# A decoder step on eight cores: two more buffers for raw weights, over constants and decays, and later transposes in the last stage

## Chip, cores and metric

The kernel runs on the 8 NeuronCores of one Trainium2 chip. Every core runs the same program on its own slice of the tokens and reads all weights for itself; the cores exchange nothing. The metric is the device time of the slowest core in microseconds (us).

## What is computed

One layer of a hybrid decoder, in float32, for a prompt of 512 tokens and 8 sampled tokens with a past of 256 keys each:

```
h = RMSNorm(x);  z = h @ W_in                     # D = 2048 -> 7168: Qa, K, V (attention), Qr, F, I, G (recurrence)
o_att = differential attention over 8 heads (rotary, QK norm, causal, paged past)
o_rnn = HGRN2 gated recurrence over 8 heads, state 128 x 128, times silu(G)
x = x + concat(o_att, o_rnn) @ W_out              # 2048 -> 2048
x = x + (silu(conv3(h2 @ W_gate)) * (h2 @ W_up)) @ W_down      # h2 = RMSNorm(x), 2048 -> 5632 -> 2048
x = x + sigmoid(RMSNorm(x) @ W_ple_gate) * (p @ W_ple_proj)    # "ple", 2048 -> 2048 and 256 -> 2048
```

## The kernel before

**Work and weights.** A core owns 64 prompt tokens, 2 tokens of halo and 2 samples: 68 rows (`M`). Only for K, V, F and I does it compute all 512 positions of the window. Weights come in chunks of 512 rows by 512 columns, 1 MB in SBUF as 128 x 2048 float32. There are 224 chunks, numbered by `c`: 0 to 55 are `W_in` (46 to 51 are V 0 with two of G between, 52 to 55 are V 1), 56 to 71 `W_out`, 72 to 159 `W_gate` and `W_up` in 11 groups of eight, 160 to 203 `W_down` (four column groups of eleven), 204 to 223 ple (four groups of one half chunk of `W_ple_proj` and four of `W_ple_gate`).

**Each chunk takes four steps.** SyncE (SP) issues its DMA into a raw buffer (L518). ScalarE (ACT) rounds it to float32r, `w_hi` (`high`, a call of L853). VectorE (DVE) makes the remainder `w_lo = w_raw - w_hi` (`low`, L1161). TensorE (PE) multiplies: x_hi by w_hi and x_lo by w_hi (L718, L719), then x_hi by w_lo (L722): 12 matmuls for 68 rows, 48 for a whole window (L732, L733). A raw buffer is free again when `low` of its chunk is done (`lo_ready`). There are two pairs of w_hi and w_lo, and three from chunk 65 on.

**Raw buffers.** Three are kept for the whole run. Others lie over tensors that die when the mixers end, and each has in `RAW_SLOTS` the chunk from which it may be used: `fb`, three pairs `window 1` to `window 3` over the normalised input hT, and `fa`; eleven in all. `ring` gives each chunk, at build time, the free buffer that was used longest ago. What a first use waits for stands in `weights` (L497 to L518): fb for the recurrent product of the second head group (`or`, 1) and for the DMAs that write the recurrent states out; a window pair for the V 1 chunk that last reads its part of hT; fa for the mixed recurrent output (`rnn_mixed`). SP's queue is in order: a DMA that waits holds back all behind it.

**Order on the engines.** It is written out by hand: each engine walks the chunks, and tables say after which chunk a small task stands (`AFTER`: transposes, scores, states), and whether ACT and DVE take it ahead of their next conversion (`HASTE`). After the last chunk of a column group of `W_down` DVE adds the product to `x_mine` (L1322), PE transposes the new columns (`h3T`, a call of L551), and DVE writes them as `mixT_hi` and `mixT_lo` for the ple products. The root of the ple norm needs the sum of squares (`ple_sum`, L1395) and two ScalarE calls with a table load each (`inverse_root`). `x_mine` and `p_mine` are loaded by SP among the weights (L539, L540).

Of the kernel before, what the change touches and what calls it, by code (L numbers as in the profile page):

```python
# [23 lines left out]
P = 128  # L24
# [84 lines left out]

HASTE = [C_FFN - N_OUT + n + 1 for n in range(N_OUT)] + [C_DOWN + DOWN_CHUNKS * (n + 1) for n in range(N_OUT)]  # L110

# [13 lines left out]

RAW_SLOTS = [("kept", 0)] * 3 + [("fb", C_OUT - 5)] + [(f"window {i}", C_OUT - 3 + 3 * i) for i in (1, 2, 3) for _ in range(2)] + [("fa", C_OUT + 2)]
RAW_FROM = [c for _, c in RAW_SLOTS]
# [164 lines left out]
def program(nc, a, o):  # L292
    ctx, mix_ctx, late_ctx, first_ctx = ExitStack(), ExitStack(), ExitStack(), ExitStack()

# [13 lines left out]

    const = sb("const", [P, NCONST])
# [3 lines left out]
    rope_k = sb("rope_k", [P, 4, TILES, DK // 2])  # L313
    rope_q = sb("rope_q", [P, 4, DK // 2])
    stat = sb("stat", [P, 128])
# [6 lines left out]
    def K(name):  # L322
        at, w = _K[name]
        return const[:, at:at + w]

# [26 lines left out]
    f_smp = sb("f_smp", [P, 2, GH, SLOTS], F32, mix_ctx)  # L352
    o_rnn = sb("o_rnn", [M, HEADS * P], F32, mix_ctx)
    root_row = sb("root_row", [P, SEQ], F32, mix_ctx)
    mix_ctx.close()
# [29 lines left out]
    g_silu = gate_place[0:M, 0:HEADS * P]  # L385
    r_sq = fa_flat[0:M, HEADS * P:2 * HEADS * P]
    a_sq = past[0:M, 0, 0:COLS]
# [6 lines left out]

    mixT_hi = sb("mixT_hi", [P, KT, M], F32R, late_ctx)
    mixT_lo = sb("mixT_lo", [P, KT, M], F32R, late_ctx)
    pT_hi = sb("pT_hi", [P, PT, M], F32R, late_ctx)
# [27 lines left out]
    tap = sb("tap", [P, 2, CK, OWN], F32, late_ctx)  # L425
    w_raw += [fb[:, :, :]] + [w_window[x * (KT // CK - 1) + i] for i in range(KT // CK - 1) for x in range(2)] + [fa[:, :, :]]
    late_ctx.close()

    sb("before_xT", [P, at_tok], F32, first_ctx)
# [66 lines left out]
    def _(sync):  # L496
        def weights(c):  # L497

            s, use, last = RAW_RING[c]
            if last is not None:  # L500
                sync.wait_ge(lo_ready, last + 1)
            elif RAW_WHERE[s] == "fb":

                sync.wait_ge(b_full, task("or", NG - 1)[1])
                sync.wait_ge(flag("state_out"), 16 * STATE_DMAS * NG)
            elif RAW_WHERE[s] == "fa":

                sync.wait_ge(flag("rnn_mixed"), 1)
            elif RAW_WHERE[s] != "kept":

                sync.wait_ge(w_used, W_IN.index(("V", 1, int(RAW_WHERE[s][-1]) - 1)) + 1)
            if c == 0:
                h = CK * COLS // 2
                sync.dma_start(flat(raw(c), c)[:, 0:h], source(c)[:, 0:h]).then_inc(flag("first_half_in"), 16)
                columns_in(0, 1)
                sync.dma_start(flat(raw(c), c)[:, h:], source(c)[:, h:]).then_inc(landed[s], 16)
            else:
                sync.dma_start(flat(raw(c), c), source(c)).then_inc(landed[s], 16)  # L518
# [30 lines left out]
    def _(pe):  # L549
# [209 lines left out]
        def large(c, banks):  # L759
# [80 lines left out]
    def _(act):  # L840
# [134 lines left out]
        def later(c):  # L975
# [168 lines left out]
    def _(dve):  # L1144
# [181 lines left out]
        def later(c):  # L1326
# [59 lines left out]
            if c == end_of("G", NG - 1):  # L1386
# [25 lines left out]
        def small(what, *i):  # L1412
# [71 lines left out]
            elif what in ("h2T", "h3T"):  # L1484
# [32 lines left out]
    def _(pool):  # L1517
# [231 lines left out]
```

## Time and profile before

| | |
|---|---|
| time before, median of 3 runs | 1024.74 us (1020.17, 1024.74, 1115.37) |
| profiled execution | 1018.87 us |
| its span, slowest of 8 cores | 1017.1 us (all cores 1013.3 to 1017.1) |
| busy: PE, DVE, ACT, POOL | 975.1, 673.9, 608.6, 173.5 us |
| HBM read | 244.44 MB per core |

All times in the rows are us from the start of core 7's span, the slowest core. "SPq" is SyncE's queue. A row of the timeline has the start, the time from there to the end of the last merged instruction, engine, line, operation, names and count, and in brackets the idle time ahead of it and what ended that.

### The profile page before, as it was taken

How to read it: one execution, taken by the hardware profiler on the slowest of the kernel's cores; microseconds unless marked ns; L12 is line 12 of the kernel's file. 1: busy time of each engine (PE TensorE's matmuls, PEld its weight loads, DVE VectorE, ACT ScalarE, POOL GpSimd, SP SyncE). 2: the span in 40 equal slices, each digit the busy share in tenths (PEclk: the TensorE clock that was granted, in tenths of full speed). 3: DMA queues.
4: the chain of work that ended last, by engine and by line, in shares of the span. 5: the costliest groups of instructions: out<-in, count | busy, mean ns of one | idle time of the engine just before them, and what ended most of it. 6: DMA issues, size and time to landing. Idle time of an engine off the chain costs nothing.

```text
span 1017.1 us, 11212 instructions; the slowest of 8 cores (1013.3 to 1017.1 us)
## 1 busy us (share of the span) xinstructions
PE 975.1 (96%) x4536; PEld 656.1 (65%) x4536; DVE 673.9 (66%) x603; ACT 608.6 (60%) x571; POOL 173.5 (17%) x141
## 2 busy tenths in 40 slices
PE   5999999999999999999999999999999998998897
PEld 4877767677776777778765566666555554555554
DVE  4847265577353673514279899988777777778777
ACT  4664473654423653233467887788777776666684
POOL 0100505100000000000200166654343320000000
PEclk9999999999999999999999999999999999999999
DMA  9636535544333344066999999999999999999992
GB/s 284 201 125 211 191 132 186 172 145 146 124 125 113 125 127 143 29 212 203 276 285 332 344 343 334 339 343 341 332 343 343 333 341 340 347 336 340 342 321 102
DMA packets 37403, 247.93 MB, mean 244 GB/s; under 512 B 5197, under 2 KB 5537, under 8 KB 8868
## 3 DMA queue, kind: packets, MB, share of 16 engines
q1 hardware_dynamic: 33784, 238.71, 69.7%
q0 software_dynamic: 3568, 8.51, 3.1%
q8 instruction: 36, 0.59, 0.2%
q14 instruction: 15, 0.12, 0.1%
HBM read 244.44 MB, written 2.81 MB: 243 GB/s over the span
## 4 chain that ended last, share of the span: by engine, by line
PE 63%; DMA 24%; ACT 5%; DVE 4%; issue 3%; SPq 0%; ACTq 0%; DVEq 0%
PE product L732 27%; PE product L733 9%; DMA w_raw_window<-in_w_down 9%; PE product L722 7%; PE product L718 7%; PE product L719 7%; DMA w_raw_window<-in_w_up 6%; ACT w_hi L853 3%; DVE w_lo L1161 3%; DMA w_raw<-in_w_down 3%; DMA w_raw_window<-in_w_gate 3%; DMA w_raw_window<-in_w_ple_gate 3%; PE scratch L551 1%; DMA w_raw<-in_w_in 1%; PE scratch L587 1%
## 5 line engine op out<-in xcount | busy, mean ns | idle before, releaser
L1161 DVE TENSOR_TENSOR w_lo<-w_raw,w_hi 128x2048 fp32r<-128x2048 f32 (+1 forms) x99 | 227.2, 2302 | 162.9 <-ACT w_hi L853 162.5
L853 ACT ACTIVATE w_hi<-w_raw 128x2048 fp32r<-128x2048 f32 (+1 forms) x100 | 187.5, 1879 | 158.8 <-PE product L732 76.8
L1161 DVE TENSOR_TENSOR w_lo<-w_raw_window,w_hi 128x2048 fp32r<-128x2048 f32 x92 | 213.2, 2325 | 58.5 <-ACT w_hi L853 58.4
L853 ACT ACTIVATE w_hi<-w_raw_window 128x2048 fp32r<-128x2048 f32 x92 | 174.7, 1905 | 61.8 <-DMA w_raw_window<-in_w_down 25.3
L732 PE MATMUL product<-w_hi,hT_hi 128*128 128x512 f32 x384 | 154.5, 402 | 12.2 <-ACT w_hi L853 12.2
L732 PE MATMUL product<-w_hi,hT_lo 128*128 128x512 f32 x384 | 152.1, 396 | 0.0
L718 PE MATMUL product<-w_hi,h2T_hi 128*68 128x512 f32 x352 | 139.6, 396 | 1.0 <-ACT w_hi L853 0.7
L719 PE MATMUL product<-w_hi,h2T_lo 128*68 128x512 f32 x352 | 138.6, 394 | 0.0
L722 PE MATMUL product<-w_lo,h2T_hi 128*68 128x512 f32 x352 | 96.5, 396 | 2.8 <-DVE w_lo L1161 2.6
L732 PEld LDWEIGHTS product<-w_hi,hT_hi 128*128 128x128 f32 x384 | 72.9, 190 | 34.8 <-ACT w_hi L853 12.6
L732 PE MATMUL product<-w_lo,hT_hi 128*128 128x512 f32 x384 | 93.2, 395 | 0.0
L732 PEld LDWEIGHTS product<-w_hi,hT_lo 128*128 128x128 f32 x384 | 72.9, 190 | 16.8 <-issue 0.5
L732 PEld LDWEIGHTS product<-w_lo,hT_hi 128*128 128x128 f32 x384 | 72.1, 188 | 17.1
L722 PEld LDWEIGHTS product<-w_lo,h2T_hi 128*68 128x68 f32 x352 | 47.2, 138 | 40.4 <-DVE w_lo L1161 11.5
L718 PEld LDWEIGHTS product<-w_hi,h2T_hi 128*68 128x68 f32 x352 | 48.7, 138 | 34.4 <-issue 3.1
L718 PE MATMUL product<-w_hi,act_hi 128*68 128x512 f32 x176 | 70.1, 398 | 0.4 <-ACT w_hi L853 0.3
L719 PE MATMUL product<-w_hi,act_lo 128*68 128x512 f32 x176 | 70.1, 398 | 0.0
L719 PEld LDWEIGHTS product<-w_hi,h2T_lo 128*68 128x68 f32 x352 | 48.7, 138 | 29.5
L1161 DVE TENSOR_TENSOR w_lo<-fb,w_hi 128x2048 fp32r<-128x2048 f32 (+1 forms) x17 | 38.7, 2278 | 28.8 <-ACT w_hi L853 28.7
L718 PE MATMUL product<-w_hi,mixT_hi 128*68 128x512 f32 x128 | 51.5, 402 | 2.6 <-ACT w_hi L853 2.6
L733 PE MATMUL product<-hT_hi,w_hi 128*128 128x512 f32 x128 | 52.4, 409 | 0.0
L733 PE MATMUL product<-hT_lo,w_hi 128*128 128x512 f32 x128 | 51.4, 402 | 0.0
(257 smaller groups left out, 1323.7 us busy)
## 6 DMA issues: line engine op xcount, KB each, us to landing
w_raw<-in_w_in SPq DMA_DIRECT2D x53, 1024.0 KB, 4.9
w_raw_window<-in_w_gate SPq DMA_DIRECT2D x24, 1024.0 KB, 23.8
w_raw_window<-in_w_up SPq DMA_DIRECT2D x24, 1024.0 KB, 25.0
w_raw_window<-in_w_down SPq DMA_DIRECT2D x24, 1024.0 KB, 29.7
w_raw<-in_w_gate SPq DMA_DIRECT2D x12, 1024.0 KB, 22.3
w_raw<-in_w_up SPq DMA_DIRECT2D x12, 1024.0 KB, 24.0
w_raw<-in_w_down SPq DMA_DIRECT2D x12, 1024.0 KB, 29.6
w_raw_window<-in_w_out SPq DMA_DIRECT2D x10, 1024.0 KB, 9.1
```

Of the source, the lines that this page charges most:

```text
L551: return pe.transpose(out, in_, ident[0:n, 0:n])
L587: mm = pe.matmul(bank[0:M, :], qT[half, n, :], kT[half, n, :], start=True, stop=True)
L718: pe.matmul(bank[0:M, :], hi[:, at + k, :], w_h[:, k, :], start=first and k == 0, stop=False)
L719: pe.matmul(bank[0:M, :], lo[:, at + k, :], w_h[:, k, :], start=False, stop=False)
L722: mm = pe.matmul(bank[0:M, :], hi[:, at + k, :], w_l[:, k, :], start=False, stop=last and k == n - 1)
L732: return pe.matmul(banks[b][:, :], x[:, part], ws[:, k, :], start=first, stop=stop)
L733: return pe.matmul(banks[b][:, :], ws[:, k, part], x, start=first, stop=stop)
L853: return nc.scalar.activation(out, in_, f, **kw)
L1161: dve.tensor_tensor(flat(lo, c), flat(raw(c), c), flat(hi, c).bitcast(F32), ALU.subtract).then_inc(lo_ready, 1)
```

## The change

Two raw buffers are added, thirteen in all. `consts` lies over the part of the constants that only the mixers use (the masks and selectors) and over the rotary tables; `decay` lies over the decay factors of the recurrence. For that the constants are split into a small kept tensor and `more_const`, and `mixT` moves from the start of the late region to the place of the dead `qT`. `fa` waits for the last recurrent product (`or`, 1) and no longer for `rnn_mixed`; so that it may, the squares of the recurrent output (`r_sq`) go to `past`. The first uses have another order: decay, fa, consts, fb, then the windows. `x_mine` is loaded ahead of chunk 71 (it was 70). The transposes `h3T` stand two chunks later (the last one chunk later), their result goes to the dead `h2T`, and the ple sum and root stand after the second ple chunk: the sum came after the last chunk of `W_down`, the root with the first sigmoid.

```
-HASTE = [...] + [C_DOWN + DOWN_CHUNKS * (n + 1) for n in range(N_OUT)]
+HASTE = [...] + [C_DOWN + DOWN_CHUNKS * (n + 1) + (2 if n < N_OUT - 1 else 1) for n in range(N_OUT)]
...
-RAW_SLOTS = [("kept", 0)] * 3 + [("fb", C_OUT - 5)] + [(f"window {i}", C_OUT - 3 + 3 * i) for i in (1, 2, 3) for _ in range(2)] + [("fa", C_OUT + 2)]
+RAW_SLOTS = [("kept", 0)] * 3 + [("decay", C_OUT), ("fa", C_OUT), ("consts", C_OUT - 1), ("fb", C_OUT + 1)]
+RAW_SLOTS += [(f"window {i}", C_OUT - 2 + 3 * i) for i in (1, 2, 3) for _ in range(2)]
...
-    r_sq = fa_flat[0:M, HEADS * P:2 * HEADS * P]
+    r_sq = past[0:M, :, :].rearrange("p a b -> p (a b)")[:, 0:HEADS * P]
...
             elif RAW_WHERE[s] == "fa":
-                sync.wait_ge(flag("rnn_mixed"), 1)
+                sync.wait_ge(b_full, task("or", NG - 1)[1])
+            elif RAW_WHERE[s] == "decay":
+                sync.wait_ge(b_full, task("or", NG - 1)[1])
+                sync.wait_ge(*read("SF", NG - 1))
+            elif RAW_WHERE[s] == "consts":
+                sync.wait_ge(b_full, task("ib", NG - 1, SLOTS - 1)[1])
+                sync.wait_ge(*read("sw", HEADS - 1, 1))
+                sync.wait_ge(flag("k_roped"), NG)
+                sync.wait_ge(flag("q_roped"), NG)
...
-            if c == max(RAW_FROM) + 8:
+            if c == C_OUT + 15:
...
-                if n == 0:
-                    act.wait_ge(flag("ple_sum"), 1)
-                    inverse_root(ST_OUT + 9, 1, D, M, "ple_root")
                     act.wait_ge(flag("ple_root"), 1)
...
+            elif c == C_PLE + 1:
+                act.wait_ge(flag("ple_sum"), 1)
+                inverse_root(ST_OUT + 9, 1, D, M, "ple_root")
...
-            elif c in (C_FFN - 1, C_PLE - 1):
-                last = c == C_PLE - 1
+            elif c in (C_FFN - 1, C_PLE + 1):
+                last = c == C_PLE + 1
```

SyncE's queue before, from chunk 13 on; the second row is chunk 51, the next three 52 to 54, then 55, and from `w_raw_window<-in_w_out` on 56 and the rest of `W_out`:

```order
L518 DMA w_raw<-in_w_in 128x2048 [waits lo_ready] x38
L518 DMA fb<-in_w_in 128x2048 [waits state_out,scratch_full]
L518 DMA w_raw<-in_w_in 128x2048 [waits lo_ready] x3
L518 DMA fb<-in_w_in 128x2048 [waits lo_ready]
L518 DMA w_raw_window<-in_w_out 128x2048 [waits w_used] x2
L518 DMA fa<-in_w_out 128x2048 [waits rnn_mixed]
L518 DMA w_raw_window<-in_w_out 128x2048 [waits w_used] x2
L518 DMA w_raw<-in_w_out 128x2048 [waits lo_ready]
L518 DMA w_raw_window<-in_w_out 128x2048 [waits w_used] x2
L518 DMA w_raw<-in_w_out 128x2048 [waits lo_ready] x2
L518 DMA fb<-in_w_out 128x2048 [waits lo_ready]
```

The same place of the changed kernel; the first row ends with chunk 54, then come 55 (consts), 56 (decay), 57 (fa), 58 (fb), and 59 to 64 in the windows:

```order
L537 DMA w_raw<-in_w_in 128x2048 [waits lo_ready] x42
L537 DMA w_raw_consts<-in_w_in 128x2048 [waits k_roped,q_roped,scratch2_free,scratch_full]
L537 DMA w_raw_decay<-in_w_out 128x2048 [waits scratch1_free,scratch_full]
L537 DMA fa<-in_w_out 128x2048 [waits scratch_full]
L537 DMA fb<-in_w_out 128x2048 [waits state_out,scratch_full]
L537 DMA w_raw_window<-in_w_out 128x2048 [waits w_used] x6
L537 DMA w_raw<-in_w_out 128x2048 [waits lo_ready] x3
L537 DMA w_raw_consts<-in_w_out 128x2048 [waits lo_ready]
L537 DMA w_raw_decay<-in_w_out 128x2048 [waits lo_ready]
```

Chunks 51 to 54 now use the kept buffers, the state write-out is waited for only by chunk 58, and each window pair takes chunks three numbers higher than before (59 and 60 in window 1, which had 56 and 57).

ScalarE before, from the conversion of chunk 207 to that of chunk 212 (one row a conversion, the half chunk 209 has 1024 columns):

```order
L853 ACTIVATE w_hi<-w_raw 128x2048 [waits w_used,landed1]
L853 ACTIVATE w_hi<-w_raw 128x2048 [waits w_used,landed2]
L853 ACTIVATE w_hi<-fb 128x1024 [waits w_used,landed3]
L853 ACTIVATE w_hi<-w_raw_window 128x2048 [waits w_used,landed4]
L853 ACTIVATE w_hi<-w_raw_window 128x2048 [waits w_used,landed5]
L853 ACT_TABLE_LOAD
L853 ACTIVATE stat<-stat,const 68x1 [waits ple_sum]
L853 ACT_TABLE_LOAD
L853 ACTIVATE stat<-stat 68x1 [waits scalar_step]
L853 ACT_TABLE_LOAD [waits conv_out0,w_used]
L853 ACTIVATE g_nat<-product,stat 68x512 [waits ple_root]
L853 ACTIVATE w_hi<-fa 128x2048 [waits w_used,landed10]
```

The same stretch of the changed kernel, from chunk 207 on:

```order
L872 ACTIVATE w_hi<-w_raw_window 128x2048 [waits w_used,landed12]
L872 ACTIVATE w_hi<-w_raw 128x2048 [waits w_used,landed1]
L872 ACT_TABLE_LOAD
L872 ACTIVATE stat<-stat,const 68x1 [waits ple_sum]
L872 ACT_TABLE_LOAD
L872 ACTIVATE stat<-stat 68x1 [waits scalar_step]
L872 ACTIVATE w_hi<-w_raw 128x1024 [waits w_used,landed2]
L872 ACTIVATE w_hi<-w_raw 128x2048 [waits w_used,landed0]
L872 ACTIVATE w_hi<-w_raw_consts 128x2048 [waits w_used,landed5]
L872 ACT_TABLE_LOAD [waits conv_out0,w_used]
L872 ACTIVATE g_nat<-product,stat 68x512 [waits ple_root]
L872 ACTIVATE w_hi<-w_raw_decay 128x2048 [waits w_used,landed3]
```

The two calls of the root with their table loads stand three conversions earlier; the table load and the sigmoid that use it stay behind chunk 211.

## Rows read from the trace of the kernel before

**Rows 1.** The page: busy DMA engines and their rate in 40 equal slices.

```profile
DMA  9636535544333344066999999999999999999992
GB/s 284 201 125 211 191 132 186 172 145 146 124 125 113 125 127 143 29 212 203 276 285 332 344 343 334 339 343 341 332 343 343 333 341 340 347 336 340 342 321 102
```

**Rows 2.** Busy time by stretch: PE, PEld, DVE, ACT, POOL, PEclk, DMA share, GB/s.

```profile
407.00:440.00 33.00, 33.00 (x178) 25.46 (x176) 13.25 (x28) 6.48 (x7) 2.27 (x3) 1.00 0.08 24
...
460.00:465.40 5.40, 5.40 (x25) 4.39 (x24) 3.51 (x3) 3.48 (x5) 0.00 (x0) 1.00 0.00 0
...
476.60:487.70 11.10, 11.10 (x52) 8.73 (x54) 2.29 (x1) 1.92 (x1) 0.00 (x0) 1.00 0.89 285
487.70:505.40 17.70, 17.70 (x137) 14.71 (x138) 5.14 (x6) 8.98 (x13) 3.91 (x4) 1.00 0.89 272
...
560.00:674.00 114.00, 113.27 (x521) 68.51 (x520) 102.19 (x58) 93.95 (x91) 56.51 (x32) 1.00 1.00 340
674.00:950.00 276.00, 264.55 (x1150) 150.83 (x1149) 217.06 (x116) 193.73 (x153) 63.99 (x46) 0.99 0.99 340
...
990.00:1005.00 15.00, 15.00 (x66) 8.97 (x65) 13.16 (x9) 11.08 (x7) 0.53 (x1) 1.00 0.51 191
```

**Rows 3.** SyncE's queue: waits from 395 to 530 us, total, times, longest.

```profile
SPq L505 <- DMA out_rnn_smp<-fb: 37.9, 1, 37.9
SPq L518 <- PE product L732: 33.4, 3, 15.9
```

**Rows 4.** SyncE's queue: timeline of weight DMAs, 380 to 490 us.

```profile
380.04 15.19 SPq L518 DMA_DIRECT2D w_raw<-in_w_in  x3
439.77 0.33 SPq L518 DMA_DIRECT2D fb<-in_w_in  x1
...
465.44 0.80 SPq L518 DMA_DIRECT2D w_raw_window<-in_w_out  x2
...
476.59 0.80 SPq L518 DMA_DIRECT2D w_raw_window<-in_w_out  x2
477.43 0.43 SPq L518 DMA_DIRECT2D w_raw<-in_w_out  x1
487.72 1.74 SPq L518 DMA_DIRECT2D w_raw_window<-in_w_out  x2
```

**Rows 5.** The page: DMA issues, KB each, median us from issue to landing.

```profile
w_raw<-in_w_in SPq DMA_DIRECT2D x53, 1024.0 KB, 4.9
...
w_raw_window<-in_w_down SPq DMA_DIRECT2D x24, 1024.0 KB, 29.7
```

**Rows 6.** DVE: the remainders of chunks 48, 50 and 51.

```profile
408.98 2.29 DVE L1161 TENSOR_TENSOR w_lo<-w_raw,w_hi 128x2048 fp32r<-128x2048 f32 x1 [3.40 <-ACT w_hi L853]
...
427.57 2.28 DVE L1161 TENSOR_TENSOR w_lo<-w_raw,w_hi 128x2048 fp32r<-128x2048 f32 x1
...
446.92 2.29 DVE L1161 TENSOR_TENSOR w_lo<-fb,w_hi 128x2048 fp32r<-128x2048 f32 x1 [15.44 <-ACT w_hi L853]
```

**Rows 7.** PE line 551 from 850 us on (16 transposes h3T): idle time until, times.

```profile
  DVE x_mine L1322: 8.5, 4
```

**Rows 8.** ACT: timeline of the last stage.

```profile
973.56 1.28 ACT L853 ACT_TABLE_LOAD   x1
...
978.56 1.90 ACT L853 ACTIVATE w_hi<-fa 128x2048 fp32r<-128x2048 f32 x1
...
990.01 1.92 ACT L853 ACTIVATE w_hi<-w_raw_window 128x2048 fp32r<-128x2048 f32 x1 [0.69 <-DMA w_raw_window<-in_w_ple_gate]
...
1005.12 1.92 ACT L853 ACTIVATE w_hi<-fa 128x2048 fp32r<-128x2048 f32 x1 [0.57 <-DMA fa<-in_w_ple_gate]
1011.94 0.68 ACT L853 ACTIVATE g_nat<-product,stat 68x512 f32<-68x512 f32 x1 [4.89 <-PE product L722]
```

**Rows 9.** DVE: timeline of the last two remainders.

```profile
1005.66 2.28 DVE L1161 TENSOR_TENSOR w_lo<-w_raw_window,w_hi 128x2048 fp32r<-128x2048 f32 x1
1007.86 2.28 DVE L1161 TENSOR_TENSOR w_lo<-fa,w_hi 128x2048 fp32r<-128x2048 f32 x1
```

More of the change, by code:

```diff
@@ L107, in scratch_first @@
     return c + 1 in WINDOW or c in HASTE
-HASTE = [C_FFN - N_OUT + n + 1 for n in range(N_OUT)] + [C_DOWN + DOWN_CHUNKS * (n + 1) for n in range(N_OUT)]
+HASTE = [C_FFN - N_OUT + n + 1 for n in range(N_OUT)] + [C_DOWN + DOWN_CHUNKS * (n + 1) + (2 if n < N_OUT - 1 else 1) for n in range(N_OUT)]
 def before_own(c):
@@ L292, in program @@
 def program(nc, a, o):
-    ctx, mix_ctx, late_ctx, first_ctx = ExitStack(), ExitStack(), ExitStack(), ExitStack()
+    ctx, mix_ctx, late_ctx, first_ctx, early_ctx, turned_ctx = [ExitStack() for _ in range(6)]
     words = {}
@@ L306, in flag @@
         return S[name]
-    const = sb("const", [P, NCONST])
+    more_const = sb("more_const", [P, NCONST - FEW], F32, early_ctx)
+    rope_k = sb("rope_k", [P, 4, TILES, DK // 2], F32, early_ctx)
+    rope_q = sb("rope_q", [P, 4, DK // 2], F32, early_ctx)
+    early_ctx.close()
+    w_consts = sb("w_raw_consts", [P, CK, COLS])
+    const = sb("const", [P, FEW])
     vecs = sb("vecs", [P, NVECS])
@@ L312, in program @@
     rows = sb("rows", [P, NROWS])
-    rope_k = sb("rope_k", [P, 4, TILES, DK // 2])
-    rope_q = sb("rope_q", [P, 4, DK // 2])
     stat = sb("stat", [P, 128])
@@ L323, in K @@
         at, w = _K[name]
-        return const[:, at:at + w]
+        return const[:, at:at + w] if at < FEW else more_const[:, at - FEW:at - FEW + w]
     def vec(at, n=1):
@@ L346, in program @@
     pages = sb("pages", [P, PG, COLS], F32, mix_ctx)
+    at_qT = words[mix_ctx]
     qT = sb("qT", [P, HEADS, M], F32, mix_ctx)
@@ L352, in program @@
     f_smp = sb("f_smp", [P, 2, GH, SLOTS], F32, mix_ctx)
+    root_row = sb("root_row", [P, SEQ], F32, mix_ctx)
     o_rnn = sb("o_rnn", [M, HEADS * P], F32, mix_ctx)
-    root_row = sb("root_row", [P, SEQ], F32, mix_ctx)
     mix_ctx.close()
@@ L392, in skip @@
         sb(f"kept_to_{to}", [P, to - words[late_ctx]], F32, late_ctx)
-    mixT_hi = sb("mixT_hi", [P, KT, M], F32R, late_ctx)
-    mixT_lo = sb("mixT_lo", [P, KT, M], F32R, late_ctx)
+    w_decay = sb("w_raw_decay", [P, CK, COLS], F32, late_ctx)
     pT_hi = sb("pT_hi", [P, PT, M], F32R, late_ctx)
@@ L425, in program @@
     tap = sb("tap", [P, 2, CK, OWN], F32, late_ctx)
-    w_raw += [fb[:, :, :]] + [w_window[x * (KT // CK - 1) + i] for i in range(KT // CK - 1) for x in range(2)] + [fa[:, :, :]]
+    w_raw += [w_decay, fa[:, :, :], w_consts, fb[:, :, :]] + [w_window[x * (KT // CK - 1) + i] for i in range(KT // CK - 1) for x in range(2)]
     late_ctx.close()
+    sb("kept_to_qT", [P, at_qT], F32, turned_ctx)
+    mixT_hi = sb("mixT_hi", [P, KT, M], F32R, turned_ctx)
+    mixT_lo = sb("mixT_lo", [P, KT, M], F32R, turned_ctx)
+    turned_ctx.close()
     sb("before_xT", [P, at_tok], F32, first_ctx)
@@ L531, in _ @@
             if c == end_of("K", 1):
-                sync.dma_start(const[:, FEW:], a["consts"][:, FEW:]).then_inc(flag("more_const_in"), 16)
+                sync.dma_start(more_const[:, :], a["consts"][:, FEW:]).then_inc(flag("more_const_in"), 16)
                 sync.dma_start(conv_old[:, :, :, :].rearrange("p f s w -> p (f s w)"), a["conv_old"]).then_inc(flag("conv_old_in"), 16)
-            if c == max(RAW_FROM) + 8:
+            if c == C_OUT + 15:
                 sync.wait_ge(w_used, C_OUT)
@@ L801, in large @@
                         pe.wait_ge(flag("hT_again"), N_OUT + x)
-                    rows_chunk(c, banks[0], mixT_hi, mixT_lo, x == 1, x == IN_CHUNKS, (x - 1) * CK)
+                    rows_chunk(c, banks[0], h2T_hi, h2T_lo, x == 1, x == IN_CHUNKS, (x - 1) * CK)
             return banks
@@ L1492, in small @@
                 dve.tensor_tensor(hx[:, :, :], bank[:, 0:CK * M].rearrange("p (k t) -> p k t", k=CK), spread(norm, P, CK, M), ALU.mult).then_inc(free, 1)
-                hi, lo = [y[:, n * CK:(n + 1) * CK, :] for y in ((mixT_hi, mixT_lo) if second else (h2T_hi, h2T_lo))]
+                hi, lo = [y[:, n * CK:(n + 1) * CK, :] for y in (h2T_hi, h2T_lo)]
                 dve.wait_ge(*read(what, n))
@@ L1560, in _ @@
         pool.wait_ge(flag(f"xT_in{IN_CHUNKS - 1}"), 16)
-        pool.dma_start(const[:, 0:FEW], a["consts"][:, 0:FEW]).then_inc(flag("const_in"), 16)
+        pool.dma_start(const[:, :], a["consts"][:, 0:FEW]).then_inc(flag("const_in"), 16)
         pool.dma_start(trig_in, a["trig"]).then_inc(flag("small_in"), 16)
```

## Prediction

> **What bounds the kernel now.** I read first the 40 slices of the page, then busy time by stretch, then the waits and the timeline of SyncE's queue, last the end of the run on ACT and DVE. The slices [rows 1] show two halves. In the first the DMA engines are half idle; slice 17 (407 to 432 us) moves 29 GB/s. From slice 20 on they are at nine tenths or more, and from 22 to 38 at 332 to 347 GB/s. By stretch [rows 2] the same: a share of 0.08 from 407 to 440 us, nothing from 460 to 465, 0.89 up to 505, then 0.99 to 1.00 at 340 GB/s from 560 to 950. PE is busy in all of the first stretches (33.00 of 33.00 us, 11.10 of 11.10), and idle for 11.5 of 276 us from 674 to 950: there it waits for weights. A weight DMA lands 4.9 us after its issue in W_in, and 29.7 us after it in W_down [rows 5]: in the second half several chunks always queue. So up to about 560 us the mixers on PE set the pace, later the stream of weights does, and to the end: the last two conversions that still wait, at 990.01 and 1005.12 us, are released by a DMA [rows 8].
>
> A stream that is full from 488 to 1005 us ends earlier only if fewer bytes are left when it becomes full, or if its rate rises. A chunk is 128 x 2048 x 4 bytes, 1.049 MB; at 340 GB/s it takes 3.08 us.
>
> **What stands in SyncE's queue before the stream is full.** Chunks 48 to 50 go out from 380.0 to 395.2 us. Chunk 51 then waits 37.9 us for the states to be written out of fb, to 439.77 [rows 3, 4]; 52 to 55 stand behind it. Three waits for PE follow, 33.4 us in all: the window pairs are released at 465.4, 476.6 and 487.7 us. At 476.6 to 477.9 three chunks go out (59 to 61), so that from 487.7 on chunk 62 is the next. Three chunks take 9.2 us, and the engines end them about when the next pair is released.
>
> **The two buffers.** Chunks 51, 52 and 53 now wait only for the remainders of 48, 49 and 50, of which the first ends at 411.3 and the last at 429.9 us [rows 6]. They load while the engines are idle. Chunk 54 waits for the remainder of 51, which before waited for its DMA and ended at 449.2; that is its latest time now. The added waits of consts, decay and fa (`ib`, `sw`, `or`, `SF`) all belong to work ahead of the write-out that ended at 439.77, so they are over when chunks 55 to 58 reach the head of the queue. Five chunks, 54 to 58, are thus out by about 450 and landed by 450 + 5 x 3.08 = 465.4 us. What is queued behind them is window 1, and that isn't released before 465.4: PE is busy throughout and its order there is the same, so the three releases don't move. Two chunks go out at each: 59 and 60, 61 and 62, and from 487.7 on chunk 63 is the next. The lead at the moment when the stream becomes full is therefore **one chunk**, not two and not the 40 us of idle engines: of the three chunks loaded early, the windows give two back, since no kept buffer comes between them any more, and the engines idle some 3 us ahead of 487.7.
>
> From there on 64 to 68 follow at once (their buffers' last chunks 52 to 55 are converted, 69 waits for the remainder of 56). That is enough queued work to stay full. So the gain is 1 x 3.08 = 3.1 us. The bounds are 0 (the lead is given back) and 6.2 us (both buffers become lead); I take 3.1, which the queue gives.
>
> The Trainium skill (HBM Reference, Specifications) puts the share of a core at about 358 GB/s when both cores of a memory domain stream. The 340 of [rows 2] is 95% of it, so by the page the stream waits for memory, not for buffers. If it did wait for buffers, the sum by the page's figure could shrink by 5% of the stream; it stays out of my sum.
>
> **Moves that cost no instruction.** `mixT`, the squares and the result of `h3T` change their place only. `x_mine` goes out one chunk later, 3.1 us at most; it is read first when the product of chunk 68 is added, and there PE, not the stream, sets the pace: nothing.
>
> **Transposes.** PE stands 8.5 us in all at four places until DVE has added the product to `x_mine` [rows 7]. Two chunks later the sum is there, so these stalls go. What is late next is the weights: a PE that comes earlier waits for `w_hi`. The stream is the cover, so I count nothing; without it the gain would be 8.5 us.
>
> **The ple root.** On ACT it holds the conversions back from 973.56 to 978.56, 5.0 us, and the loss is made good by 990.01, where a conversion waits for its DMA again [rows 8]. Now two of three table loads and the two calls come three conversions earlier, but ACT waits there for `ple_sum`, behind a remainder of 2.3 us on DVE; behind ACT stand the conversions of 209 and 210, behind these PE. That is again about 5 us, 14 chunks ahead of the end, and covered in the same way; if it were not, 5 us would be lost.
>
> **The end.** The last conversion ends at 1005.12 + 1.92 = 1007.04, its remainder begins at 1007.86, because DVE was at that of the chunk before [rows 8, 9]. Of these 0.8 us, which an earlier PE and root may give back, I take half: 0.4 (0 to 0.8).
>
> **Sum**, against the profiled execution of 1018.87 us (span 1017.1 and 1.8 around it): 1018.87 - 3.1 - 0.4 = 1015.4. The runs shown begin 1.3 us above that execution, and their median lies 5.9 above it. I add 1.3: **1016.7 us**.
>
> **Rivals.**
> 1. *Nothing comes of it.* The stream becomes full where it did, or the lead is lost to the 3 us of idle engines before 487.7. For it: the releases of the windows are untouched. Against: at 487.7 one buffer less is to be filled. 1018.87 + 1.3 = 1020.2 us.
> 2. *The deeper queue raises the rate.* The best slice has 347 GB/s. If all of 560 to 990 us ran so, 430 x (1 - 340/347) = 8.7 us would go too: 1008.0 us. Against: shares of 0.99 to 1.00 leave no idle engine to fill.
> 3. *Slower: a few late DMA engines end later.* From 990 to 1005 us the share is 0.51 at 191 GB/s [rows 2]: many engines are done while the others hold the last chunks; 15 x (1 - 191/340) = 6.6 us go there. The stream ends with its latest engine. Two more buffers may let the early engines run two chunks further ahead of it, so that it comes off worse in the shared rate, up to 2 x 3.08 = 6.2 us later. It decides once the lag grows by more than 3.5/3.08, 1.1 chunks. At the end: 1018.87 - 3.5 + 6.2 + 1.3 = 1022.9 us. Against: before, too, chunks queue for 29.7 us, so buffers don't limit the early engines there. The Trainium skill (DMA: Bandwidth & Descriptors, "Why a DMA increments its semaphore by 16 and not by 1") names a source of such a lag: a DMA of SP uses the largest number of engines up to 16 that divides its rows. By that rule `x_mine`, 68 rows, would load on 4 of them. The half share of the last 15 us agrees; no row says which engines they are. `x_mine` is the same in both kernels.
>
> **How the numbers follow.** Forecast 0.60, nothing 0.20, higher rate 0.08, late engines 0.12. The forecast's own range is 1012 to 1021 (0 to 6.2 us for the lead, a few us between runs). The rivals lie at 1008 and 1022.9, runs of one kernel lay 4.6 us apart (1020.17, 1024.74): 1008 to 1025. A measurement of this kernel tells about 2%, 20 us, from no change; no case reaches that: removing all waits for weights would give PE's idle time, 11.5 us in the long stretch and a few more. Within 2%: 0.95; 0.02 and 0.03 are left to what I don't see.
>
> **What would show it.** Right: three weight DMAs between 407 and 435 us; five by 450; pairs at 465.4, 476.6 and 487.7, the last being 63 and 64; DMA share near 1 from 490 on at 340 GB/s; the last conversion released by its DMA 3 us earlier; no waits of the transposes for `x_mine`. Wrong: window releases that move, a rate other than 340, or an end set by ACT or DVE and not by a DMA.

## The result and the profile after

The changed kernel took 1014.50 us (median of 17 runs, from 1013.58), the kernel before 1024.74 us (median of 17 runs). Some executions of either kernel fall into a slower state (up to 1115 us before, 1069 us after), so the ratio is taken from the fast ones alone: 0.9928, 95% interval 0.9908 to 0.9947, or 7.4 us (5.4 to 9.4). Measured beside the kernel before on two chips, in the experiments below, it gained 0.53% and 0.43%. The profiled executions are 4.2 us apart: 1014.64 after, 1018.87 before.

The slices of the slowest core after (core 5; before it was core 7) answer to [rows 1]. Slice 17, which moved 29 GB/s, moves 104. The 18th falls from 212 to 157, the 20th from 276 to 239, where the engines work at seven tenths in place of nine. From the 22nd to the 38th slice they are at nine tenths or more in both, and the last one moves 130 in place of 102.

```profile
DMA  9636545443424244356799999999999999999993
GB/s 283 205 125 205 196 136 171 165 162 132 146 104 135 103 147 146 104 157 223 239 293 342 345 343 325 343 345 335 335 343 343 330 343 344 328 345 345 344 311 130
```

Busy time by stretch, the columns of [rows 2]. The DMA engines now work ahead of 440 us (share 0.36, before 0.08) and between 460 and 465 us (0.71, before 0.00), and are less busy from 476.6 to 487.7 (0.59, before 0.89). The long stretches have the same 339 to 340 GB/s, and PE is busy 269.5 of 276 us in place of 264.55.

```profile
407.00:440.00 33.00, 33.00 (x177) 25.46 (x177) 13.25 (x28) 6.48 (x7) 2.27 (x3) 1.00 0.36 120
460.00:465.40 5.40, 5.40 (x25) 4.39 (x24) 3.51 (x3) 3.45 (x5) 0.00 (x0) 1.00 0.71 275
476.60:487.70 11.10, 11.10 (x52) 8.76 (x54) 2.29 (x1) 1.92 (x1) 0.00 (x0) 1.00 0.59 190
...
560.00:674.00 114.00, 113.25 (x522) 68.49 (x520) 102.23 (x58) 93.93 (x91) 56.62 (x32) 1.00 1.00 340
674.00:950.00 276.00, 269.50 (x1170) 151.73 (x1169) 221.51 (x118) 195.94 (x155) 66.12 (x46) 1.00 1.00 339
```

SyncE's waits from 395 to 530 us, beside [rows 3]: the wait for the states in `fb` is gone; what it waits for now are the remainders, which are the queue's normal limit, and PE's three releases of the windows.

```profile
SPq L537 <- DVE w_lo L1181: 80.8, 10, 16.1
SPq L537 <- PE product L751: 37.7, 3, 17.0
```

SyncE's timeline, beside [rows 4], start and length first. Three weight DMAs from 411.26 us on, five from 444.78 to 447.89, then the six windows:

```profile
411.26 18.90 SPq L537 DMA_DIRECT2D w_raw<-in_w_in  x3
...
445.29 0.33 SPq L537 DMA_DIRECT2D w_raw_consts<-in_w_in  x1
445.72 0.37 SPq L537 DMA_DIRECT2D w_raw_decay<-in_w_out  x1
446.14 1.63 SPq L537 DMA_DIRECT2D fa<-in_w_out  x1
447.89 0.49 SPq L537 DMA_DIRECT2D fb<-in_w_out  x1
465.41 23.08 SPq L537 DMA_DIRECT2D w_raw_window<-in_w_out  x6
488.53 2.78 SPq L537 DMA_DIRECT2D w_raw<-in_w_out  x3
```

All waits of PE from 850 to 1010 us follow: none is for `x_mine`, where [rows 7] had 8.5 us. PE waits for weights instead.

```profile
PE product L741 <- DVE w_lo L1181: 4.5, 17, 0.5
PE product L737 <- ACT w_hi L872: 3.0, 4, 1.8
```

ACT at the moved ple root and at the end, beside [rows 8]. The root holds conversions back from 959.85 (the end of the one begun at 957.93) to 964.68 us, 4.8 us in place of 5.0. The last conversion is still released by its DMA, at 1001.02 in place of 1005.12 us, and the last sigmoid comes 6.86 us behind it (before 6.82).

```profile
957.93 1.92 ACT L872 ACTIVATE w_hi<-w_raw 128x2048 fp32r<-128x2048 f32 x1 [0.76 <-DMA w_raw<-in_w_ple_gate]
959.87 1.28 ACT L872 ACT_TABLE_LOAD   x1
962.96 0.29 ACT L872 ACTIVATE stat<-stat,const 68x1 f32<-68x1 f32 x1 [1.81 <-DVE stat L1415]
963.27 1.28 ACT L872 ACT_TABLE_LOAD   x1
964.57 0.20 ACT L872 ACTIVATE stat<-stat 68x1 f32<-68x1 f32 x1
964.68 2.85 ACT L872 ACTIVATE w_hi<-w_raw 128x1024 fp32r<-128x1024 f32 x2
...
1001.02 1.92 ACT L872 ACTIVATE w_hi<-w_raw 128x2048 fp32r<-128x2048 f32 x1 [0.54 <-DMA w_raw<-in_w_ple_gate]
1007.88 0.68 ACT L872 ACTIVATE g_nat<-product,stat 68x512 f32<-68x512 f32 x1 [4.95 <-PE product L741]
```

So the steps on the list of what would show it right are there, on this core, but for one: the stream is not at 340 GB/s from 490 us on. On core 5 the stretch from 487.7 to 505.4 us has a share of 0.83 and 250 GB/s (core 7 before: 0.89 and 272), and from 490 to 531 us both have 291 to 292. The full rate comes at 531 us. The question left was how much each part brings, and why the gain was larger than the sum.

### The profile page after: what moved, and what is told of

The parts are those of the page before. It is cut to its first block, busy times and chain, and to the rows that moved or that the text cites. A ratio compares the mean times of both kernels' runs of the same rounds, so it can differ in the third digit from the quotient of the medians.

```text
span 1012.8 us, 11215 instructions; the slowest of 8 cores (1006.3 to 1012.8 us)
## 1 busy us (share of the span) xinstructions
PE 976.2 (96%) x4536; PEld 652.3 (64%) x4536; DVE 675.0 (67%) x603; ACT 608.0 (60%) x571; POOL 175.8 (17%) x141
## 4 chain that ended last, share of the span: by engine, by line
PE 50%; DMA 27%; ACT 9%; POOL 6%; issue 4%; DVE 4%; SPq 0%; ACTq 0%; DVEq 0%
PE product L751 27%; DMA w_raw<-in_w_down 10%; PE product L752 9%; ACT w_hi L872 6%; DMA w_raw_consts<-in_w_gate 3%; DMA w_raw<-in_w_up 3%; DMA w_raw_decay<-in_w_up 3%; PE product L741 3%; DMA w_raw<-in_w_ple_gate 3%; DMA w_raw_window<-in_w_ple_gate 3%; DVE w_lo L1181 3%; PE product L737 3%; PE product L738 3%; POOL tap L1645 1%; POOL conv L1646 1%
## 5 line engine op out<-in xcount | busy, mean ns | idle before, releaser
L1181 DVE TENSOR_TENSOR w_lo<-w_raw,w_hi 128x2048 fp32r<-128x2048 f32 x94 | 216.1, 2309 | 182.0 <-ACT w_hi L872 181.8
L872 ACT ACTIVATE w_hi<-w_raw 128x2048 fp32r<-128x2048 f32 (+1 forms) x95 | 178.7, 1886 | 154.7 <-PE product L751 81.5
L1181 DVE TENSOR_TENSOR w_lo<-w_raw_window,w_hi 128x2048 fp32r<-128x2048 f32 (+1 forms) x78 | 178.8, 2306 | 39.6 <-ACT w_hi L872 39.4
L872 ACT ACTIVATE w_hi<-w_raw_window 128x2048 fp32r<-128x2048 f32 (+1 forms) x78 | 147.0, 1893 | 54.6 <-DMA w_raw_window<-in_w_down 22.4
L737 PE MATMUL product<-w_hi,h2T_hi 128*68 128x512 f32 x416 | 164.8, 396 | 1.2 <-ACT w_hi L872 1.1
L738 PE MATMUL product<-w_hi,h2T_lo 128*68 128x512 f32 x416 | 163.9, 394 | 0.0
L741 PE MATMUL product<-w_lo,h2T_hi 128*68 128x512 f32 x416 | 114.3, 396 | 3.3 <-DVE w_lo L1181 3.0
L737 PEld LDWEIGHTS product<-w_hi,h2T_hi 128*68 128x68 f32 x416 | 57.5, 138 | 40.6 <-ACT w_hi L872 2.7
L738 PEld LDWEIGHTS product<-w_hi,h2T_lo 128*68 128x68 f32 x416 | 57.5, 138 | 35.5
L741 PE MATMUL product<-w_lo,act_hi 128*68 128x512 f32 x176 | 49.4, 402 | 4.4 <-DVE w_lo L1181 3.8
```

Of the source, the lines that this page charges most:

```text
L737: pe.matmul(bank[0:M, :], hi[:, at + k, :], w_h[:, k, :], start=first and k == 0, stop=False)
L738: pe.matmul(bank[0:M, :], lo[:, at + k, :], w_h[:, k, :], start=False, stop=False)
L741: mm = pe.matmul(bank[0:M, :], hi[:, at + k, :], w_l[:, k, :], start=False, stop=last and k == n - 1)
L872: return nc.scalar.activation(out, in_, f, **kw)
L1181: dve.tensor_tensor(flat(lo, c), flat(raw(c), c), flat(hi, c).bitcast(F32), ALU.subtract).then_inc(lo_ready, 1)
```

## The experiments

Each kernel has a profile, and the times are compared with the kernel before, run between them on the same chip. There were three chips: one for the first four kernels, one for the next four, one for the last four. The number that turned out to matter is the amount moved between 407 and 600 us: the GB/s that the busy time by stretch gives for 407:600 on each core, its mean over the eight cores, times 193 us. In the tables, "last" is the start of the last conversion on ACT, mean of the eight cores. In the first two profiles the amount is 48.0 MB before and 50.3 MB after, and "last" 1003.7 and 997.8 us.

### First chip: parts apart, and two attempts at more

**Buffers only.** The changed kernel with transposes, sum and root where they were:

```diff
-HASTE = [...] + [C_DOWN + DOWN_CHUNKS * (n + 1) + (2 if n < N_OUT - 1 else 1) for n in range(N_OUT)]
+HASTE = [...] + [C_DOWN + DOWN_CHUNKS * (n + 1) for n in range(N_OUT)]
...
-            elif c in (C_FFN - 1, C_PLE + 1):
+            elif c in (C_FFN - 1, C_PLE - 1):
```

> The changed kernel with its thirteen buffers, but the transposes h3T and the ple sum and root where they stood before. Theory 1 (the buffers give the gain, as a lead of the weight stream): nearly all of the gain stays, 1014 to 1018 us, ratio to the kernel before 0.991 to 0.997; the last conversion is released by its DMA at 1001 +- 2 us, and the transposes wait 8 us in all for x_mine as before. Theory 2 (the moved transposes and root give it, by fewer PE stalls and fewer stretches at the lower granted clock): 1018 us or more, ratio 0.997 to 1.002.

**Moves only.** The kernel before with these lines the other way round.

> The kernel before with eleven buffers, and only the moves of the transposes h3T, the ple sum and the root. Theory 1: 1019 to 1024 us, ratio 0.997 to 1.001, the last conversion released by its DMA at 1004 +- 2 us, no waits of the transposes for x_mine all the same. Theory 2: 1014 to 1018 us, ratio 0.991 to 0.996.

**Windows later.** The changed kernel, with the six window buffers joining at later chunks, so that kept buffers come between their pairs:

```diff
-RAW_SLOTS += [(f"window {i}", C_OUT - 2 + 3 * i) for i in (1, 2, 3) for _ in range(2)]
+RAW_SLOTS += [(f"window {i}", C_OUT + 2 + 3 * i) for i in (1, 2, 3) for _ in range(2)]
```

> The changed kernel with each window pair first used four chunks later (61, 64 and 67 for 57, 60 and 63), so that kept buffers and consts, which are free by 456 to 481 us, are refilled ahead of the windows in SyncE's queue. Theory 1 (the lead is limited to one chunk because the in-order queue stands at a window release while other buffers are free): chunks 59 to 68 fill the idle time before 488 us, the lead when the stream becomes full for good (about 531 us) grows by 3 to 4 chunks, 1003 to 1008 us, ratio 0.981 to 0.987. Rival (the lead is limited by the number of buffers alone, or the stream gives it back): no change to the changed kernel, 1013 to 1017 us, ratio 0.990 to 0.996.

**x_mine in 64 and 4 rows.** The changed kernel, with the loads of `x_mine` and `p_mine` split, and their readers waiting for 32:

```diff
-                sync.dma_start(x_mine[:, :], a["x_mine"]).then_inc(flag("x_mine_in"), 16)
...
+                for part in (slice(0, 64), slice(64, M)):
+                    sync.dma_start(x_mine[part, :], a["x_mine"][part, :]).then_inc(flag("x_mine_in"), 16)
```

> The changed kernel with the loads of x_mine and p_mine (68 rows each) split into 64 and 4 rows. Theory (a few late DMA engines end the stream, because the 68 rows load on few engines, and the lag lasts to the end): the rate of 220 to 230 GB/s around 525 us and the half share of the last 15 us go, 1008 to 1012 us, ratio 0.985 to 0.990. Rival (the lag has another cause, or the total of the stream counts alone): within 1 us of the changed kernel, ratio 0.991 to 0.995, and the share in the last 10 us of the stream stays near 0.5.

| kernel | MB, 407 to 600 | last, us | time, us | ratio (interval) |
|---|---|---|---|---|
| buffers only | 49.7 | 1002.1 | 1021.21 | 0.9975 (0.9945 to 1.0005) |
| moves only | 47.9 | 1008.9 | 1023.87 | 0.9995 (0.9978 to 1.0012) |
| windows later | 50.3 | 998.2 | 1014.82 | 0.9904 (0.9880 to 0.9928) |
| x_mine 64 + 4 | 50.0 | 998.5 | 1016.72 | 0.9908 (0.9877 to 0.9940) |

The moves alone are worth nothing that these runs can measure. The buffers alone seemed to keep a third of the gain, which pointed to an interplay: moves that pay only once the buffers are there. The traces spoke against it. The programs of buffers only and of the changed kernel are the same up to chunk 170, and their conversions were apart already ahead of that (chunk 140 at 750.0 and 747.4 us, mean of the cores), while from chunk 193 to the last they took 86.5 and 86.3 us. What differed were the bytes at 600 us, 49.7 against 50.3 MB, and the stream's rate from 600 to 900 us, 336.6 GB/s against 338.5; the four kernels of this chip have 336.0 to 337.5. By these, 1.6 and 1.7 us, the last conversions would be 3.3 us apart; they are 4.3. A chip's rate can't explain the ratio, since the kernel before ran on the same chip as buffers only, and the changed kernel wasn't run on this one. The ratio's interval, 0.9945 to 1.0005, is too wide to tell a third of the gain from most of it.

Later windows brought much less than was expected of them. SyncE reaches chunk 63 near 470 us, some 16 us earlier, but then all 13 buffers are full. In core 5's busy time by stretch the share falls to 0.46 from 497 to 505 us, and the amount at 600 us is again the 50.3 MB of the changed kernel's first profile (its two later ones, below, have 49.6 and 49.8):

```profile
487.00:497.00 10.00, 10.00 (x93) 8.45 (x84) 1.47 (x3) 3.99 (x8) 3.90 (x4) 1.00 0.95 266
497.00:505.00 8.00, 8.00 (x36) 6.23 (x35) 3.67 (x3) 5.84 (x8) 0.00 (x0) 1.00 0.46 135
407.00:600.00 193.00, 190.98 (x995) 133.98 (x994) 114.11 (x99) 107.75 (x101) 25.68 (x23) 1.00 0.81 261
```

The split of `x_mine` shows in the stretch from 490 to 531 us: 310 GB/s, mean of the eight cores, where buffers only had 293. Five cores gain, to 317 to 324; the other three stay at 290 to 298. Core 7 of the split kernel, then of buffers only:

```profile
490.00:531.00 41.00, 40.00 (x243) 27.81 (x242) 20.86 (x15) 26.39 (x26) 6.79 (x8) 1.00 1.01 317
```

```profile
490.00:531.00 41.00, 40.00 (x241) 27.69 (x240) 21.22 (x15) 26.37 (x26) 6.44 (x8) 1.00 1.01 288
```

At 600 us only 0.3 MB of it is left. The half-idle stretch at the end of the run shrinks but stays, so it doesn't come from that load alone: in the 15 us ahead of the last conversion the share is 0.67 and the rate 232 GB/s, mean of the eight cores, where buffers only had 0.53 and 193. That is 0.6 MB more, or 1.7 us. Windows later has 0.66 and 242 there, with `x_mine` whole. The Trainium skill (DMA: Bandwidth & Descriptors, "Why a DMA increments its semaphore by 16 and not by 1") has the number of engines follow from the rows, and by that 64 rows load on 16 engines and 68 on four; the higher rate of five cores agrees; no row says how many engines a load used.

### Second chip: do the moves matter behind the buffers?

Four kernels side by side: the kernel before (for its profile), the changed kernel, buffers only once more, and buffers with the moved transposes, whose sum and root stand where they were before:

```diff
+                    act.wait_ge(flag("ple_sum"), 1)
+                    inverse_root(ST_OUT + 9, 1, D, M, "ple_root")
                     act.wait_ge(flag("ple_root"), 1)
...
-            elif c == C_PLE + 1:
-                act.wait_ge(flag("ple_sum"), 1)
-                inverse_root(ST_OUT + 9, 1, D, M, "ple_root")
...
-            elif c in (C_FFN - 1, C_PLE + 1):
+            elif c in (C_FFN - 1, C_PLE - 1):
```

> The kernel before, unchanged, for a profile on the same chip as the next three runs. In the first profiles the weight stream from 600 us to 900 us ran at 339 GB/s per core before the change and at 337 GB/s in the kernel with only the buffers, on another chip: 0.7% of some 400 us, 2.7 us. Theory A (the gain is stream lead alone, and what separated the buffers-only kernel from the changed one was the rate that its chip gave): on one chip all four kernels stream at one rate, within 1 GB/s, and this one has moved 48.0 MB between 407 and 600 us. Theory B (the moves matter once the buffers are there): the rates agree as well, and the last conversions differ between the next three runs.

> The changed kernel, unchanged, on the same chip as the kernel before, buffers only, and buffers with the transposes. Both theories: 50.2 MB between 407 and 600 us, 2.2 MB or 6.5 us at 338 GB/s more than before, and a time 0.6% to 0.9% under before, 1014 to 1018 us. If this chip gives before and after the same rate and the gain is under 3 us, the lead is not what the time hangs on.

> Buffers only, a second time, now beside the changed kernel on one chip. Theory A: within 2 us of the changed kernel. Theory B: 4 to 7 us longer than the changed kernel, with the last conversions later by that and the difference arising behind chunk 179, where the programs part.

> Buffers and moved transposes, with the second sum of squares and the ple root where they were before. Theory A: within 2 us of the changed kernel. Theory B: if the transposes carry the difference (8.5 us of idle TensorE and up to four stretches at 1.2 GHz behind it), this one is within 2 us of the changed kernel and buffers-only is not; if the root carries it (5.0 us of idle TensorE near the end), this one lies with buffers-only, 4 to 7 us over the changed kernel.

| kernel | MB, 407 to 600 | last, us | time, us | ratio (interval) |
|---|---|---|---|---|
| before | 47.5 | 1007.5 | 1026.12 in the profile; median of 17 runs 1023.57 | |
| changed | 49.6 | 1002.1 | 1018.58 | 0.9947 (0.9932 to 0.9961) |
| buffers only | 49.7 | 1001.2 | 1018.72 | 0.9956 (0.9941 to 0.9971) |
| buffers and transposes | 49.5 | 1003.3 | 1021.49 | 0.9976 (0.9965 to 0.9987) |

Theory A holds for the first three, though the changed kernel itself stayed a little under what was expected of it (0.53% for 0.6 to 0.9%, 49.6 MB for 50.2). The interplay falls: on one chip buffers only is as fast as the whole change within the intervals, with the old waits in it. PE of buffers only on core 0, from 850 to 1010 us:

```profile
PE scratch L570 <- DVE x_mine L1341: 8.5, 4, 2.9
PE product L737 <- ACT w_hi L872: 3.0, 1, 3.0
```

All 8.5 us are there, and in the mean of the cores the last conversion comes no later. What the moves do give is behind the last conversion: from its start to PE's end the changed kernel took 6.8 us, mean of eight cores, buffers only 7.6. In all 14 profiles it is 7.2 us or more with the old root (five of them) and 6.8 or less with the new one.

Theory A missed the fourth: 2.9 us over the changed kernel. In the mean of the cores the profile has 1.2 us of this at the last conversion and 0.8 behind it; the slowest cores of the two profiles end within 0.4 us. The 0.8 is the old root's, as in buffers only. With 49.5 MB it was 0.1 MB behind at 600 us, 0.4 us. The rest stays open.

### Third chip: is it early bytes or a deeper queue?

**One buffer of the two.** The buffer over the decays is left out, 12 in all; `fb` and the windows join one chunk earlier, so that no chunk is left without a buffer:

```diff
-RAW_SLOTS = [("kept", 0)] * 3 + [("decay", C_OUT), ("fa", C_OUT), ("consts", C_OUT - 1), ("fb", C_OUT + 1)]
-RAW_SLOTS += [(f"window {i}", C_OUT - 2 + 3 * i) for i in (1, 2, 3) for _ in range(2)]
+RAW_SLOTS = [("kept", 0)] * 3 + [("fa", C_OUT), ("consts", C_OUT - 1), ("fb", C_OUT)]
+RAW_SLOTS += [(f"window {i}", C_OUT - 3 + 3 * i) for i in (1, 2, 3) for _ in range(2)]
...
```

> The changed kernel with 12 raw buffers in place of 13 (the one over the decays is left out). Theory L (each buffer that is free before the stream is full, near 490 us, lets one chunk of 1.049 MB more be moved, and the end comes earlier by the bytes so gained): half of the lead, 1.0 to 1.1 MB more than before between 407 and 600 us in place of 2.0 to 2.2, and half of the gain, 2 to 4 us under before. Theory D (what counts is the depth of the queue while the stream is full, or the moved waits for fa and fb): the gain does not halve; under 1.5 us with 12 buffers if the depth has to pass a point, or as large as with 13.

**Both, but late.**

```diff
-RAW_SLOTS = [("kept", 0)] * 3 + [("decay", C_OUT), ("fa", C_OUT), ("consts", C_OUT - 1), ("fb", C_OUT + 1)]
-RAW_SLOTS += [(f"window {i}", C_OUT - 2 + 3 * i) for i in (1, 2, 3) for _ in range(2)]
+RAW_SLOTS = [("kept", 0)] * 3 + [("decay", C_OUT + 24), ("fa", C_OUT + 2), ("consts", C_OUT + 25), ("fb", C_OUT - 5)]
+RAW_SLOTS += [(f"window {i}", C_OUT - 3 + 3 * i) for i in (1, 2, 3) for _ in range(2)]
```

> The changed kernel with all 13 buffers, but the two new ones join at chunks 80 and 81, near 540 us, when the stream is full already, and the others take their first chunks in the order of the kernel before. Theory L: no early bytes, so 47.5 to 48.3 MB between 407 and 600 us and a time within 2 us of before. Theory D: the same depth from 540 us on, so the gain of the changed kernel or most of it, 4 to 6 us under before, with the rate between 531 and 600 us at 343 GB/s in place of 332 to 337.

**Later windows and the split of x_mine together**, from the two diffs above.

> The changed kernel with the raw buffers over the windows handed out at later chunks and the loads of x_mine and p_mine split into 64 and 4 rows, together. Theory L: the bytes moved by 600 us set the end. Apart they had 50.3 and 50.0 MB between 407 and 600 us, against 49.5 to 50.2 of the changed kernel and of buffers alone; together 50.3 to 51.0 MB, and a time 0 to 3 us under the changed kernel. Rival: the lead is capped by the 13 buffers, whatever is done before 600 us, and the time is that of the changed kernel within 1 us.

**The changed kernel again.**

> The changed kernel, unchanged, beside the three above on one chip: 0.4% to 0.8% under before (it was 0.72% and 0.53% on two chips), 4 to 8 us, with 49.6 to 50.2 MB moved between 407 and 600 us. Theory L puts the one-buffer kernel half way between this one and before; theory D puts the late-joining one here.

| kernel | MB, 407 to 600 | last, us | time, us | ratio (interval) |
|---|---|---|---|---|
| one buffer | 49.2 | 1002.3 | 1020.46 | 0.9983 (0.9970 to 0.9996) |
| both, late | 48.4 | 1003.9 | 1019.85 | 0.9990 (0.9981 to 0.9999) |
| windows later, x_mine 64 + 4 | 50.6 | 995.8 | 1012.04 | 0.9893 (0.9852 to 0.9934) |
| changed | 49.8 | 1000.4 | 1017.14 | 0.9957 (0.9932 to 0.9982) |

Theory L holds against theory D. With the same 13 buffers, joined at 545.70 and 546.30 us in core 2's timeline, when the stream is full, 0.10% (0.01 to 0.19) is left of the gain. SyncE's queue of that kernel, the wait for `fb` at its old place:

```profile
438.80 0.33 SPq L537 DMA_DIRECT2D fb<-in_w_in  x1
439.17 2.89 SPq L537 DMA_DIRECT2D w_raw<-in_w_in  x3
...
545.70 0.42 SPq L537 DMA_DIRECT2D w_raw_decay<-in_w_gate  x1
546.30 0.60 SPq L537 DMA_DIRECT2D w_raw_consts<-in_w_gate  x1
```

One buffer gave 1.7 us (0.4 to 3.1), less than half of the changed kernel's 4.4, just under the 2 to 4 us that were expected; its 49.2 MB would have let one hope for more. But in this profile its windows were released early, the third pair at 485.8 us in the mean of the cores, against 486.9 in the changed kernel beside it and 487.5 and 488.3 in the two profiles of before. At equal release (by the line worked out below) it has some 0.6 MB more than the kernels without the new buffers. Its interval and that of the changed kernel are too wide to say that the second buffer brings more than the first. No run has the new order of the first uses with eleven buffers, so what the order gives without a buffer isn't measured.

The two later edits together beat both kernels: by the ratio 10.9 us under before (6.7 to 15.1), and 5.1 us under the changed kernel on the same chip, more than the 3 us expected at most. 0.8 MB more at 600 us is 2.5 us; the last conversions are 4.6 us earlier. The 2.1 us between them come with a fuller end: in the 15 us ahead of the last conversion the cores stream at 261 GB/s in the mean, against 209 in the changed kernel, 0.8 MB or 2.3 us.

Within one run the cores follow the same rule. On the second chip the changed kernel's core 4 and core 5 have the same program. Core 4, by stretch:

```profile
407.00:600.00 193.00, 191.01 (x995) 133.85 (x995) 114.75 (x99) 107.75 (x101) 25.70 (x23) 1.00 0.78 263
...
600.00:900.00 300.00, 294.47 (x1306) 170.41 (x1304) 250.25 (x130) 223.50 (x195) 106.18 (x68) 1.00 1.00 337
```

and core 5:

```profile
407.00:600.00 193.00, 191.01 (x992) 134.50 (x989) 110.69 (x100) 105.59 (x102) 24.64 (x21) 1.00 0.75 249
...
600.00:900.00 300.00, 293.94 (x1302) 169.19 (x1301) 247.94 (x129) 225.29 (x196) 103.02 (x70) 1.00 1.00 337
```

14 GB/s over 193 us are 2.7 MB, 8.0 us at 337 GB/s; their last conversions begin at 998.86 and 1005.85 us, 7.0 apart. Over all 14 profiles, 112 cores, the start of the last conversion falls by 3.1 us for each MB moved in that stretch (correlation -0.88); 1 MB at 337 GB/s takes 3.0 us.

## Why the prediction was right, and where its sum was short

- **What bounds the kernel.** Right for the long stretch, too early at its start: the stream was taken as full from 488 us on, and it has 291 to 292 GB/s until 531 us in both kernels. From 600 to 900 us every one of the 14 profiles streams at 336 to 339 GB/s, mean of its cores, whatever was changed. The end follows in the main from the bytes moved before that; the stretch that is half idle at the end adds to it. The Trainium skill (HBM Reference, Specifications) has about 358 GB/s for a core when both of a domain stream; the rows have 94 to 95% of that, in all of them.
- **SyncE's queue.** Right on the slowest core: three chunks early, five by 448 us, pairs at the windows' three releases, the third at 487.7.
- **The lead.** Here the sum was short. "**one chunk**, not two" was 1.05 MB; the difference of the means is 2.2 MB between 407 and 600 us on the first pair, 2.1 on the second chip. The sum was worked out on one core and up to 487.7 us. On cores with equal releases it was about right that far. Core 7 before and core 5 after:

```profile
407.00:490.00 83.00, 83.00 (x435) 65.11 (x434) 29.56 (x38) 25.84 (x27) 4.12 (x6) 1.00 0.48 154
...
531.00:600.00 69.00, 67.88 (x317) 40.74 (x316) 62.45 (x46) 55.63 (x50) 14.32 (x9) 1.00 0.99 336
```

```profile
407.00:490.00 83.00, 83.00 (x434) 65.10 (x434) 29.59 (x38) 25.71 (x27) 4.15 (x6) 1.00 0.50 164
...
531.00:600.00 69.00, 67.82 (x317) 40.77 (x316) 62.50 (x46) 55.67 (x49) 14.33 (x9) 1.00 1.00 343
```

  10 GB/s over 83 us are 0.83 MB. Then come 7 GB/s over the 69 us from 531 on, 0.48 MB, that the sum didn't have. In the means of the eight cores this stretch has 341 to 344 GB/s in all kernels that take the new buffers early and keep the windows' order with `x_mine` whole, 332 to 337 in the two of before, the moves only and the late join. The rest, 0.7 MB of the mean by 490 us, lies on cores whose windows were released earlier, the third pair at 484.7 to 485.0 us on three of them. The prediction took one core's releases for all. But the releases are not shown to be the buffers' work: their mean is 487.5 us in the profile before and 486.1, 487.6 and 486.9 in the three of the changed kernel. So the profiles were set side by side at equal release: a straight line through the third releases and the amounts of 72 cores (before twice and the moves only; the changed kernel three times, buffers only twice, buffers and transposes) has 0.47 MB less for each us of later release, and 1.6 MB more with the buffers, give or take 0.2. The first pair by itself gives 1.5 MB, the second chip 1.8. That is one and a half chunks, 4.8 us at 337 GB/s.
- **The range of that term.** The bounds, 0 and 6.2 us, hold the 4.8 us, half way between one buffer and both. The means taken as they stand, 2.1 to 2.2 MB or 6.1 to 6.6 us, lie at the upper bound, with the earlier releases in them. The choice inside the range failed, not the bounds.
- **Moves at nothing.** Right for the transposes and the root: nothing measurable alone (0.9995, 0.9978 to 1.0012) or on top of the buffers (0.9947 against 0.9956). The stream covers their waits: buffers only has all 8.5 us of them, and its last conversions are no later. That the transposes' waits go and the root keeps its 5 us was right as well. Transposes without the root were not foreseen.
- **The end, 0.4 us of 0 to 0.8.** Right in size, by other cores than the one that was read: in the mean of the cores the time from the last conversion to PE's end fell from 7.2 to 6.8 us on the first pair and on the second chip, and on the two slowest cores of the first pair not at all (6.8 us). That the size agrees is luck in part.
- **Rival 1, nothing:** fell, three ratios lie below 1. **Rival 2, a higher rate:** fell for the long stretch; a piece of it was true from 531 to 600 us. **Rival 3, late engines:** not seen as a loss: the 15 us ahead of the last conversion have 209 GB/s in the mean of the cores before and 211 after, so the lag didn't grow. It is in every profile. The split of `x_mine` and the later windows make it smaller (232, 242, both 261); the cause of the rest stays open.
- **The time.** 1016.7 forecast, 1014.5 measured. Two misses went against each other, which is luck: 3.5 us were summed for 7.4 (5.4 to 9.4), and the base, 1020.2 us after the best run shown, lies 1.7 us under the 1021.9 that the ratio gives for the kernel before. The second and third chip gave 5.4 and 4.4 us, nearer to the 4.8 that the lead is worth at equal release. Two profiles of the kernel before differ in rate by 0.6% (339.2 and 337.2 GB/s), so that kernels are best compared on one chip.

## What to carry to other kernels

When a stream fills the memory's rate to the end, count the bytes that are moved before it becomes full, on every core and up to where the rate is steady; each MB there was worth its time at that rate, and waits of other engines behind that point were worth next to nothing here. A buffer that is free before that point is worth what it loads early, and the same buffers joined later gave 0.10% here. Compare such counts at equal releases of the buffers, which differ between profiles of one kernel. Two parts of a change that were measured on different chips, with intervals as wide as the effect, should not be subtracted from each other; measured side by side, an interplay that seemed to be there was gone.

## What the hardware showed unexpectedly

Which core of the changed kernel ended last on the second chip goes back to stretches more than 700 us earlier, in which the granted clock falls to 1.2 GHz on some cores. The two cores above run the same program, and PE was busy 6.68 of 8.00 us on both just ahead of such a stretch; on one core the clock fell, on the other it stayed at 2.4 GHz. Core 4, then core 5:

```profile
255.00:263.00 8.00, 6.68 (x49) 5.15 (x48) 3.58 (x6) 7.54 (x12) 0.82 (x1) 1.00 0.39 133
263.00:269.80 6.80, 6.80 (x31) 5.55 (x30) 3.43 (x6) 0.00 (x0) 0.77 (x1) 1.00 0.66 229
```

```profile
255.00:263.00 8.00, 6.68 (x43) 4.74 (x41) 2.29 (x1) 6.88 (x11) 0.00 (x0) 1.00 0.33 117
263.00:269.80 6.80, 6.80 (x25) 5.34 (x25) 4.72 (x10) 2.11 (x2) 1.59 (x2) 0.51 0.48 169
```

Core 5 had another 3.4 us at that level at 137 us; in the 3.00 us ahead of it PE had been busy 1.89 us, on core 4 2.87. 10.2 us at half the clock are some 5.1 us of work; core 5 issued its last pair of windows from 491.4 us on, core 4 from 485.8, and the later core has the fewer bytes at 600 us. In the kernel before on the same chip cores 2 and 4 were the latest, at 491.7 and 491.8 us, and core 4 had the longest span. Late in the run no cost of such stretches can be seen: buffers only has them behind the transposes' waits (0.54 on core 3 from 853.5 to 860 us, where the changed kernel has 1.00), and its last conversions were no later.

```profile
853.50:860.00 6.50, 5.41 (x16) 3.28 (x17) 6.43 (x7) 3.17 (x4) 0.00 (x0) 0.54 0.99 340
```
